# Two weight chunks in flight in place of three, in a streamed decoder trunk on eight cores

## The chip, the cores and the metric

The kernel runs on all 8 cores of one Trainium2 chip. The metric is the device time in microseconds of the slowest core, as a median of several executions. The cores exchange nothing: each computes its own 64 tokens and reads a full copy of the weights.

## What is computed

One inference step of a decoder trunk of two layers, model width 1024, in float32. A prompt of 256 tokens and 8 samples of 8 tokens go through the same weights. Of the reference, cut:

```
for i in range(DEPTH):                                            # DEPTH = 2
    f = swiglu(rmsnorm(h, g_f1_pre), w_f1_gate, w_f1_up, w_f1_down)   # 1024 -> 2816 -> 1024
    h = h + 0.5 * rmsnorm(f, g_f1_post)
    z = rmsnorm(h, g_mix_pre) @ w_in                              # one projection for three branches
    ya = (pooled means of a - a) @ pool_w * pool_scale            # windows 2, 4, 8, 16
    yb = bg * causal_dwconv3(cg * v)
    yc = silu(layernorm(causal_dwconv31(ga * sigmoid(gg))))
    m = sum over branches of sigmoid(gate_b) * (y_b @ w_out_b)
    h = h + rmsnorm(m @ w_o, g_mix_post)
    f = swiglu(rmsnorm(h, g_f2_pre), w_f2_gate, w_f2_up, w_f2_down)
    h = h + 0.5 * rmsnorm(f, g_f2_post)
    h = h + rmsnorm((p[i] @ w_ple_proj) * sigmoid(rmsnorm(h, g_ple_pre) @ w_ple_gate), g_ple_post)
return rmsnorm(h, g_final), and the last rows of the three branches' inputs
```

Each core has 64 tokens (in the first layer's early phases 32 more, the halo that the convolution looks back on), so every weight is used for few tokens and all weights have to be read once.

## The kernel before

All weights are laid out in advance as one stream of 210 chunks in the order of use. A chunk is 128 partitions of 2048 float32 (8 KB each, 1 MB together): four blocks of 512 columns. In SBUF there is a ring of 15 chunk slots, `raw` (`RING = 15`, line 170).

SyncE runs one loop over the chunks (lines 442 to 461). For chunk c it waits at line 453 until an earlier chunk has landed in full, namely `c - FLIGHT` with `FLIGHT = 3` (line 173). `landed(c)` (line 365) is the semaphore of the chunk's slot: a DMA adds 16 to it, one for each DMA engine that is done. At line 455 it waits, from chunk 15 on, until TensorE is done with the chunk that had the slot before (`chunk_done`). Then line 461 issues the chunk's DMA. The last chunk goes in two halves (lines 458 and 459). Between them SyncE issues a few other loads at fixed places of the loop: `p_raw` at c = 15 (line 445), and in each layer, eight chunks ahead of the mixing phase, `hist` and `pw` (lines 450 and 451, 752 KB and 256 KB), which have no wait for a landing. After the loop SyncE stores half of y (line 463).

ScalarE issues the loads of the start (x, the halo, the parameters) and the stores of the states on its own queue.

TensorE takes the chunks in the same order (`blocks(c)`, line 526): it waits for `landed(c)`, multiplies each block with the tokens' activations into PSUM, and adds one to `chunk_done`. In between it does the transposes, statistics and small products that the phases need. VectorE, ScalarE and GpSimd follow at fixed chunk counts (`JOBS`, with `evict`, `turn` and `use` steps). The operand of the first products, `xb`, is made by VectorE from x and the parameters (line 1011).

Of the kernel before, what the change touches and what calls it, by code (L numbers as in the profile page):

```python
# [169 lines left out]
RING = 15  # L170


FLIGHT = 3

WARM = dict(squares=4, rms=4)

# [54 lines left out]
def build(nc, x, x_halo, par, rows_dram, p, pool_w, hist_dram, stream, y, states):  # L231
    with ExitStack() as ctx:
# [132 lines left out]
        def landed(c):  # L365
            return raw_in[c % RING], 16 * (c // RING + 1)
# [74 lines left out]
        def _(sp):  # L441
            for c in range(NCHUNK):
                if c == RING:
                    sp.dma_start(p_raw[:, :, :, :], p.rearrange("p (l k t) -> p l k t", l=DEPTH, t=MAIN)).then_inc(p_in, 16)
                for L in range(DEPTH):
                    if c == MIX0[L] - 8:
# [4 lines left out]
                        sp.dma_start(pw[:, :, :], pool_w.rearrange("p (l g d) -> p l g d", l=DEPTH, d=P)[:, L]).then_inc(pw_in, 16)  # L451
                if c >= FLIGHT:
                    sp.wait_ge(*landed(c - FLIGHT))  # L453
                if c >= RING:
# [968 lines left out]
```

## Time and profile before

| | |
|---|---|
| median of 3 runs | 678.11 us (675.47 to 678.17) |
| the profiled execution | 677.77 us |
| its span on the slowest core (core 7) | 676.2 us |
| spans of the eight cores | 673.8 to 676.2 us |
| HBM read | 223.15 MB per core |
| busy: TensorE, VectorE, ScalarE, GpSimd | 520.0, 95.7, 78.1, 74.4 us |
| DMA engines, mean share of the weight queue | 97.0% |

The span is from the first to the last instruction of a core; the rest of the execution's time lies around it. TensorE's busy time comes from modelled ends of pipelined matmuls. A DMA share of 1.00 means that each of the 16 DMA engines had a packet open all the time; how fast the packets went is told by the GB/s beside it.

### The profile page before, as it was taken

What the parts mean: (1) busy time and instruction counts of PE and PEld (TensorE: products, weight loads), DVE (VectorE), ACT (ScalarE), POOL (GpSimd) and SP (SyncE); (2) the same over time, 40 slices, a digit from 0 to 9 for tenths busy, and PEclk for the clock granted to TensorE, in tenths of its full rate; (3) what the DMA queues carried; (4) which work ended last, traced back from release to release, by engine and by line L of the source; (5) the groups of instructions that cost most, each with busy time, mean ns of one, the idle gap of its engine ahead of it and who ended that gap; (6) DMA issues with size and microseconds to landing.
All of it is one profiled execution on the core that took longest, in us unless ns stands there. A gap on an engine that the chain in (4) does not pass through costs nothing.

```text
span 676.2 us, 7550 instructions; the slowest of 8 cores (673.8 to 676.2 us)
## 1 busy us (share of the span) xinstructions
PE 520.0 (77%) x2602; PEld 183.1 (27%) x2602; DVE 95.7 (14%) x233; ACT 78.1 (12%) x167; POOL 74.4 (11%) x113
## 2 busy tenths in 40 slices
PE   0999999799989896676886765777767677676665
PEld 0223242322333432222332222232222132222222
DVE  0001100201631101000110100010531110000013
ACT  1011120102210110100111010002120010100001
POOL 1000000003570000000000000002580000000001
PEclk9999999989999999999999999899999999999998
DMA  8999999999999999999999999999999999999995
GB/s 242 346 340 342 338 309 334 346 345 344 316 341 348 343 344 328 344 337 348 341 332 334 341 342 329 344 335 336 337 346 347 341 333 342 342 347 343 341 335 216
DMA packets 32112, 225.45 MB, mean 333 GB/s; under 512 B 3577, under 2 KB 3961, under 8 KB 5323
## 3 DMA queue, kind: packets, MB, share of 16 engines
q1 hardware_dynamic: 31248, 222.54, 97.0%
q10 hardware_dynamic: 827, 2.43, 1.0%
q8 instruction: 22, 0.36, 0.2%
q14 instruction: 15, 0.12, 0.1%
HBM read 223.15 MB, written 1.80 MB: 333 GB/s over the span
## 4 chain that ended last, share of the span: by engine, by line
DMA 97%; issue 1%; DVE 0%; SPq 0%; PE 0%; POOL 0%; ACT 0%; DVEq 0%; ACTq 0%; POOLq 0%
DMA raw<-in_stream 97%; PE ps L520 0%; SPq L453 0%; SPq L455 0%; DVE z L1098 0%; POOL rms L1187 0%; DVE part L1080 0%; SPq L461 0%; DVE fg L1082 0%; ACT fg L842 0%; DVE z L1084 0%; DVE var L1090 0%; DVE var L1002 0%; DVE var L1092 0%; DVEq L952 0%
## 5 line engine op out<-in xcount | busy, mean ns | idle before, releaser
L539 PE MATMUL ps<-raw,xb 128*64 128x512 f32 (+1 forms) x1216 | 280.0, 588 | 69.8 <-DMA raw<-in_stream 62.5
L539 PEld LDWEIGHTS ps<-raw,xb 128*64 128x64 f32 x1216 | 84.6, 138 | 232.1 <-issue 228.5
L539 PE MATMUL ps<-raw,mid_main 128*64 128x512 f32 x352 | 87.2, 616 | 37.6 <-DMA raw<-in_stream 37.4
L1187 POOL TENSOR_TENSOR rms<-var,minus_half 128x1 f32<-128x1 f32 (+1 forms) x22 | 12.9, 588 | 545.6 <-DVE var L1002 544.6
L539 PEld LDWEIGHTS ps<-raw,mid_main 128*64 128x64 f32 x352 | 24.8, 139 | 94.1 <-issue 93.9
L959 DVE TENSOR_TENSOR gs<-ps,sig 128x256 f32<-128x256 f32 (+1 forms) x24 | 9.7, 403 | 253.3 <-ACT sig L792 253.3
L1214 POOL TENSOR_TENSOR prod<-cseg,pars 128x496 f32<-128x496 f32 x32 | 36.8, 1180 | 5.8 <-DVE cc L1109 5.3
L559 PE MATMUL ps<-raw,xh 128*32 128x512 f32 (+1 forms) x288 | 37.1, 593 | 0.0
L758 ACT ACTIVATE z<-ps,rms 128x512 f32<-128x512 f32 (+1 forms) x30 | 19.8, 660 | 131.5 <-PE ps L539 97.6
L539 PE MATMUL ps<-raw,ys 128*64 128x512 f32 x96 | 22.4, 597 | 6.1 <-DMA raw<-in_stream 6.1
L1109 DVE TENSOR_REDUCE cc<-prod 128x16 f32<-128x496 f32 x32 | 21.0, 667 | 24.5 <-POOL prod L1214 24.4
L792 ACT ACTIVATE sig<-ps 128x256 f32<-128x256 f32 (+1 forms) x28 | 10.3, 369 | 119.4 <-PE ps L569 119.2
L1035 DVE TENSOR_TENSOR fg<-ps,gain 128x512 f32<-128x512 f32 x6 | 4.2, 692 | 131.9 <-ACT xm L848 131.9
L569 PE MATMUL ps<-ident,z 128*128 128x128 f32 x112 | 18.8, 288 | 0.0
L848 ACT ACTIVATE xm<-ps 128x512 f32<-128x512 f32 x6 | 3.6, 598 | 127.4 <-PE ps L539 101.8
L639 PE MATMUL ps<-ident,ht 128*128 128x128 f32 x32 | 6.7, 304 | 15.0 <-DMA ht<-in_x 9.1
L569 PEld LDWEIGHTS ps<-ident,z 128*128 128x128 f32 x112 | 11.7, 141 | 22.9 <-issue 22.9
L539 PE MATMUL ps<-raw,xm 128*64 128x512 f32 x64 | 14.6, 597 | 2.8 <-DMA raw<-in_stream 1.6
L631 PE MATMUL ps<-ident 128*128 128x128 f32 x112 | 16.1, 286 | 0.0
L631 PEld LDWEIGHTS ps<-ident 128*128 128x128 f32 x112 | 13.6, 191 | 5.7 <-issue 5.7
L559 PEld LDWEIGHTS ps<-raw,xh 128*32 128x32 f32 x288 | 5.9, 109 | 28.7 <-issue 28.3
L881 ACT ACTIVATE gain<-ps 128x512 f32<-128x512 f32 x9 | 5.4, 598 | 69.2 <-PE ps L656 69.2
(134 smaller groups left out, 229.6 us busy)
## 6 DMA issues: line engine op xcount, KB each, us to landing
raw<-in_stream SPq DMA_DIRECT2D x209, 1024.0 KB, 9.1
hist<-in_hist SPq DMA_DIRECT2D x2, 752.0 KB, 11.0
raw<-in_stream SPq DMA_DIRECT2D x2, 512.0 KB, 8.9
out_states<-kept ACTq DMA_DIRECT2D x1, 752.0 KB, 3.3
out_states<-hist ACTq DMA_DIRECT2D x1, 752.0 KB, 4.6
pw<-in_pool_w SPq DMA_DIRECT2D x2, 256.0 KB, 11.8
pars<-in_par ACTq DMA_DIRECT2D x1, 316.5 KB, 14.4
ht<-in_x ACTq DMA_DIRECT2D x1, 256.0 KB, 7.9
```

Source lines behind the costliest of these rows:

```text
L539: mm = pe.matmul(acc(b.q, slice(MAIN * tile, MAIN * (tile + 1)), to), stationary(j, b.k), chunk(c, cols), start=b.start, stop=b.stop, skip ...
L559: mm = pe.matmul(hacc(b.q, slice(at, at + HALO), to), s, chunk(c, cols), start=b.first_pair, stop=b.last_pair, skip_group_check=True)
L569: mm = pe.transpose(fm(q)[:, k, :], z[:, n % 2, k * P:(k + 1) * P], ident[:, :])
L631: pe.matmul(acc(q, slice(0, P), slice(0, P)), ident[:, :], ident[:, :], start=True, stop=True, skip_group_check=True)
L639: mm = pe.transpose(ps[:, TURNB, k * P:(k + 1) * P], src[:, k * P:(k + 1) * P], ident[:, :])
L758: act.activation(z[:, n % 2, cols], acc(q, slice(0, P), cols), ACT.Copy, scale=scale).then_inc(z_ready, 1)
L792: act.activation(parts(sig, q), right(q) if j.ph == "glu" else left(q), f).then_inc(sig_ready, 1)
L881: act.activation(gain[:, n % GBUF, :], ps[:, TURNB, 0:BANK], ACT.Copy).then_inc(gain_ready, 1)
L959: after(step(dve.tensor_tensor(g, left(q), parts(sig, q), ALU.mult)))
L1109: dve.tensor_reduce(cc[:, u // PARTS, first:first + MAIN // PARTS], prod[:, n % 2, :].rearrange("p (w k) -> p w k", k=CK), AXIS.X, ALU.add ...
L1187: pool.tensor_tensor(rms[0:rows, r:r + 1], var[0:rows, r:r + 1], minus_half[0:rows, :], ALU.pow).then_inc(rms_ready, 1)
L1214: pool.tensor_tensor(prod[:, n % 2, :].rearrange("p (s r k) -> p s r k", r=SLEN, k=CK), src, w, ALU.mult).then_inc(prod_ready, 1)
```

## The change

One constant is changed. A chunk's request then waits for the landing of the second-last chunk, so that at most two chunks are requested and not yet landed, where it was three.

```
-FLIGHT = 3
+FLIGHT = 2
```

It is used in one place only:

```
                if c >= FLIGHT:
                    sp.wait_ge(*landed(c - FLIGHT))
```

The ring of 15 slots, the wait on `chunk_done`, the order of all DMAs on SyncE's queue and the work of the other engines are the same.

## Rows read from the trace of the kernel before

**Rows 1.** The page: busy time, weight queue, chain that ended last, issues (us to landing).

```profile
PE 520.0 (77%) x2602; PEld 183.1 (27%) x2602; DVE 95.7 (14%) x233; ACT 78.1 (12%) x167; POOL 74.4 (11%) x113
...
q1 hardware_dynamic: 31248, 222.54, 97.0%
...
DMA 97%; issue 1%; DVE 0%; SPq 0%; PE 0%; POOL 0%; ACT 0%; DVEq 0%; ACTq 0%; POOLq 0%
...
raw<-in_stream SPq DMA_DIRECT2D x209, 1024.0 KB, 9.1
```

**Rows 2.** Waits of SyncE's queue and of TensorE: total us, times, longest us.

```profile
SPq L453 <- DMA raw<-in_stream: 559.2, 207, 7.1
...
PE ps L539 <- DMA raw<-in_stream: 108.5, 103, 5.3
```

**Rows 3.** Chain of waits from 283 to 293 us: start us, us, what.

```profile
283.29 9.07 DMA raw<-in_stream
292.36 0.02 issue
...
292.48 8.91 DMA raw<-in_stream
```

**Rows 4.** Stretches, last columns clock, DMA share, GB/s: cores 7, 0, 6.

```profile
190.00:400.00 210.00, 161.09 (x755) 59.78 (x750) 25.09 (x61) 19.73 (x41) 12.65 (x30) 0.99 1.00 341
...
400.00:655.00 255.00, 179.53 (x825) 65.46 (x821) 35.72 (x82) 24.14 (x51) 32.53 (x43) 0.98 1.00 340
...
400.00:655.00 255.00, 181.65 (x824) 65.84 (x821) 35.86 (x82) 23.80 (x50) 32.64 (x43) 0.97 1.00 340
```

**Rows 5.** Stretches of 5 us on core 7, same columns.

```profile
265.00:270.00 5.00, 3.66 (x18) 1.16 (x14) 0.85 (x2) 0.39 (x1) 0.00 (x0) 1.00 1.03 301
...
280.00:285.00 5.00, 3.80 (x18) 1.15 (x16) 0.84 (x2) 0.39 (x1) 0.00 (x0) 1.00 1.02 369
```

**Rows 6.** The start: first request in SyncE's timeline, then stretches, same columns.

```profile
1.07 0.39 SPq L461 DMA_DIRECT2D raw<-in_stream  x1
...
1.00:2.00 1.00, 0.00 (x0) 0.00 (x0) 0.17 (x2) 0.00 (x0) 0.50 (x3) 1.00 0.00 0
2.00:2.50 0.50, 0.00 (x0) 0.00 (x0) 0.00 (x0) 0.00 (x0) 0.50 (x2) 1.00 0.50 82
...
3.00:3.50 0.50, 0.00 (x0) 0.00 (x0) 0.00 (x0) 0.00 (x0) 0.50 (x4) 1.00 0.72 233
...
4.00:5.00 1.00, 0.00 (x0) 0.00 (x0) 0.00 (x0) 0.00 (x0) 0.00 (x0) 1.00 1.06 346
```

**Rows 7.** The stream's end: stretches on core 7, then cores 2 and 3.

```profile
663.00:665.00 2.00, 2.00 (x10) 0.57 (x8) 0.00 (x0) 0.00 (x0) 0.00 (x0) 1.00 0.85 342
...
664.00:664.50 0.50, 0.50 (x4) 0.17 (x2) 0.00 (x0) 0.00 (x0) 0.00 (x0) 1.00 0.84 344
...
665.00:665.50 0.50, 0.50 (x4) 0.00 (x0) 0.00 (x0) 0.00 (x0) 0.00 (x0) 1.00 0.14 41
...
666.00:666.50 0.50, 0.17 (x2) 0.20 (x4) 0.00 (x0) 0.50 (x1) 0.00 (x0) 1.00 0.08 33
...
662.00:663.00 1.00, 1.00 (x8) 0.35 (x4) 0.00 (x0) 0.00 (x0) 0.00 (x0) 1.00 0.77 299
...
662.00:663.00 1.00, 1.00 (x6) 0.40 (x6) 0.00 (x0) 0.00 (x0) 0.00 (x0) 1.00 1.01 414
```

**Rows 8.** Timeline: SyncE's next two requests, VectorE's xb, TensorE's first products.

```profile
8.83 0.33 SPq L461 DMA_DIRECT2D raw<-in_stream  x1
...
14.31 0.33 SPq L461 DMA_DIRECT2D raw<-in_stream  x1
...
16.69 0.76 DVE L1011 TENSOR_TENSOR xb<-ps,pars 128x256 f32<-128x256 f32 x2 [15.35 <-DMA pars<-in_par]
18.18 3.68 PE L539 MATMUL ps<-raw,xb 128*64 128x512 f32 x8
```

**Rows 9.** SyncE's timeline at the first layer's side loads (the first of two).

```profile
77.19 0.85 SPq L450 DMA_DIRECT2D hist<-in_hist  x1
```

## The prediction

> **What bounds the kernel now.** I read the page's head first. Of the 676.2 us span TensorE is busy 520 us, and nothing else comes near; but that is not the bound. The queue rows say that packets of the weight stream's queue (q1, fed by SyncE) filled 97.0% of the time of all 16 DMA engines, and the chain that ended last is 97% "DMA raw<-in_stream" [rows 1]. The kernel reads 210 chunks of 1 MB, and the time is the time of that reading plus a short start and end. The waits of SyncE tell how the queue is fed: 207 waits at line 453, one for each chunk from the fourth on, 559.2 us in all; no wait at line 455 (for a free slot of the 15) is listed [rows 2]. So TensorE never holds the stream up: it is TensorE that waits for chunks, 108.5 us in 103 waits [rows 2].
>
> The chain of waits shows one link of this loop: a chunk asked for at 283.29 lands 9.07 us later, at 292.36, and the next chunk of that chain is asked for at 292.48 [rows 3]. So landing to next request costs 0.12 us, and three chunks pass in 9.07 + 0.12 = 9.19 us: one in about 3.1 us (over the long stretches 1.0486 MB / 340 GB/s = 3.08 us). A chunk's 9.1 us [rows 1] is therefore almost all queueing behind the two before it.
>
> The long stretches settle what the engines do: DMA share 1.00 and 341 GB/s over 210 us of core 7, and 340 on cores 0 and 6 over 255 us [rows 4]. A share of 1.00 tells that each engine always has a packet open, not that it runs at its own pace: at about the same share, 5 us moved 301 GB/s once and 369 another time [rows 5].
>
> **What the change does to the sum, part by part.** It alters one number: the request for chunk c waits for the landing of c-2, not c-3. No transfer is added or taken away. 208 requests wait (c from 2) in place of 207; a wait and its issue cost what they did, 0.12 us and 0.33 us on SyncE, which is idle otherwise. Queued behind the waiting instruction on SyncE are line 455's wait, the two side loads of each layer (lines 450 and 451), the load at line 445 and at the very end the store of y. All of them move later by at most one chunk, 3.1 us; the side loads are asked for eight chunks ahead of the mixing phase, some 25 us, so nobody meets this. Line 455 waits less, as requests come later.
>
> What is paid is cover. Before, when a chunk landed, two more stood in the queue, 6.2 us of work for every engine; now one stands there, 3.1 us for the average engine. The request must turn into packets before an engine runs dry. TensorE, busy 77% [rows 1] and with 15 slots before it, gets the chunks in the same order and only feels the mean rate.
>
> Step 1, how late new packets come. From landing to request 0.12 us [rows 3]. From request to first bytes: the first chunk is asked for at 1.07; until 2.00 the share is 0.00, in 2.00 to 2.50 it is 0.50, in 3.00 to 3.50 it is 0.72, and from 4.00 it is full [rows 6]. So the first engines get work 0.9 to 1.4 us after the request, the last up to 2.9 us, though this start also carries ScalarE's loads. New packets thus reach engines from 1.05 to 3.0 us after the landing. I take 1.6 us (0.12 + 1.5) for all, nearer to the first engines, because half of them were at work by 2.5 us, and in the steady stream SyncE's requests stand alone.
>
> Step 2, when engines run dry. "Landed" means that the last of 16 engines is done; the others are ahead. How far shows only at the end of the stream, where nothing stands behind: share 0.84 at 664.0 to 664.5, 0.14 a microsecond later, and still 0.08 at 666.0 to 666.5 [rows 7]. From the first engine done to the last lie some 2.5 us. Take the engines' finishes as even over those 2.5 us: they finish the covering chunk between 0.6 and 3.1 us after the landing. With packets at 1.6 us the slowest engine never stops; those done between 0.6 and 1.6 us stop, 40% of them at the worst moment, and the mean stop is 1.0 x 1.0 / (2 x 2.5) = 0.20 us per engine and chunk. Times 208: 41.6 us, if a stopped engine's share is lost.
>
> Step 3, what of it is lost. In the last 2 us with much in flight (663 to 665) a share of 0.85 moved 342 GB/s, as much as 1.00 does in the long stretches [rows 4, 7]; in 664.0 to 664.5 it is 344 / 0.84 = 409 GB/s per full share. And in one microsecond core 3 ran at 414 with share 1.01 while core 2 stood at 0.77 [rows 7]. So an open packet goes faster when fewer are open: what 16 engines share is bounded elsewhere, and 340 / 409 = 0.83 of them suffices. Up to 17% may stop for free. If a core has this to itself, its 40% exceeds the 17% for (0.40 - 0.17) x 2.5 = 0.575 us of each chunk, and 0.23 x 0.575 / 2 = 0.066 us is lost: 13.8 us in all. If a neighbour with its own rhythm takes up the slack, the mean of the two stands at (0.40 + 0.064) / 2 = 0.23, over the line by 0.06 for 0.3 us: 0.009 us per core's landing, two landings a chunk, 0.018 x 208 = 3.7 us. Engines that stop also lose their lead and have less to stop for in the next round, which takes off some more; I take 3 us. The ends for the range: 0 and 13.8, and 41.6 if nothing is taken up. A gain is not excluded either (third rival).
>
> The HBM Reference of the Trainium skill (Specifications) gives two cores of a pair some 358 GB/s each when both stream; the 340 GB/s measured agrees with a bound of that kind, and by it the loss would be 0 and the time 678. Against this change speaks the same skill's DMA: Bandwidth & Descriptors (Anatomy of one DMA), which puts a DMA's fixed cost at about 2.0 us; counted wholly from landing to new packets, as an estimate, it would stop 60% of the engines at once, and the sum would be some 40 us, about 719. The start's rows, with half of the engines at work 0.9 to 1.4 us after the request, speak for less.
>
> Step 4, where cover is enough anyway. At the start the third chunk is asked for at the landing of the first, 8.71 us (the fourth chunk's request at 8.83 less 0.12) and no longer right behind the second. The second lands at 14.19 (14.31 less 0.12) [rows 8], so it covers 5.5 us; nothing is lost, and TensorE begins only at 18.18 because its operand xb waits for the parameters [rows 8]. At each layer's side loads (752 and 256 KB) 1 MB more is queued ungated [rows 9], so there the queue is as deep as before. The 9 us after the last landing stay.
>
> **The sum.** The profiled execution took 677.77 us with a span of 676.2; the median of the runs is 678.11. 678.11 + 3 = 681 us.
>
> **Rivals.** (a) The slack is not shared between cores, or packets come later than 1.6 us: 13.8 us, 692; with 0.20 us and nothing taken up, 719. For it: the start's last engines needed up to 2.9 us; the tail's fast microseconds were ones in which every core drained. Against: the even 340 on three cores [rows 4]. (b) Faster. Place: the moments after a landing, about 1 us of 3.1, in which fewer packets are open. Core 2 and core 3 moved 299 + 414 = 713 GB/s between them in such a microsecond against 2 x 340 [rows 4, 7]. If the memory serves a thinner crowd 5% better for a third of the time, the stream gains 1.6%: about 10 us, 668. It decides if that gain exceeds 0.018 us a chunk plus whatever stops are not taken up. Against: the same share of 1.00 gave both 301 and 369 with an unchanged queue depth [rows 5], so speed varies for other reasons. (c) The change does nothing since some other wait is last: line 453 is the wait that ends last at each chunk, so it must act; but acting and costing nothing gives 678.
>
> **How the numbers follow.** A measurement of this kernel tells about 0.5% (3.4 us) from no change. The forecast with a cost of 0 to 3.4 us, (c) included, has 0.45. (a) has 0.38 (0.31 around 692 and below, 0.07 for 700 and more). (b) has 0.17. So faster 0.17, same 0.45, slower 0.38. The likeliest case's own range is 676 to 682; the 8-in-10 range reaches up to 696, which leaves 0.10 above, and down to 671, which leaves 0.08 below.
>
> **What would show it.** The median from request to landing must fall from 9.1 to about 6.3 us (two chunks in 2 x 3.1). Waits at line 453: 208 or so. If step 2 is right, the DMA share of the long stretches falls from 1.00 to 0.94 to 0.97; if step 3 is right, GB/s there stays at 338 or more with that lower share. A rate of 333 or less with a share near 0.93 shows (a). A share unchanged at 1.00 shows that the engines' spread is smaller than step 2 takes or that packets come sooner. A rate above 343 shows (b). I would be wrong in kind if the share falls below 0.9, or if waits at line 455 appear.

## The result: 752 us, 11% slower

The changed kernel takes 752.07 us (median of 4 runs, 750.53 to 754.81) against 676.84 us for the kernel before in the same set: a ratio of 1.1105, 95% interval 1.1083 to 1.1127. The profiled execution took 751.85 us, its slowest core (core 6) has a span of 750.3 us, and the other cores 740.8 to 748.5. All eight cores lose alike. The forecast was 681 us, within a range of 671 to 696. Executions in which one die of the chip ran slower than the other, or that lay over 1.5% above the fastest (here the one of 754.81), are left out of every ratio below, and of the times of the halves by partitions.

The page of the kernel after, the lines that answer to [rows 1]:

```profile
PE 531.7 (71%) x2602; PEld 185.8 (25%) x2602; DVE 94.7 (13%) x233; ACT 77.9 (10%) x167; POOL 74.1 (10%) x113
...
GB/s 253 301 308 303 281 289 312 300 307 311 297 313 297 293 307 271 300 310 296 297 322 318 300 302 280 299 301 316 311 300 301 319 322 310 308 310 311 303 315 226
...
q1 hardware_dynamic: 31248, 222.54, 90.9%
...
DMA 97%; issue 1%; SPq 1%; DVE 0%; PE 0%; POOL 0%; ACT 0%; DVEq 0%; ACTq 0%; POOLq 0%
...
raw<-in_stream SPq DMA_DIRECT2D x209, 1024.0 KB, 6.8
```

The same row of GB/s of the kernel before:

```profile
GB/s 242 346 340 342 338 309 334 346 345 344 316 341 348 343 344 328 344 337 348 341 332 334 341 342 329 344 335 336 337 346 347 341 333 342 342 347 343 341 335 216
```

The bytes and packets are the same and the chain is the same stream, 97%. But the queue's packets fill 90.9% of the engines' time and not 97.0%, and each of the 40 slices but the first and the last moves fewer GB/s than before: the loss is spread over all chunks, not in one stage. The waits, against [rows 2] (SyncE, then TensorE):

```profile
SPq L453 <- DMA raw<-in_stream: 637.5, 208, 7.6
...
PE ps L539 <- DMA raw<-in_stream: 174.9, 126, 6.0
```

208 waits as counted beforehand, and TensorE now waits 66 us longer for chunks. The chain between 282 and 298 us, against [rows 3] (start us, us, what):

```profile
282.66 6.79 DMA raw<-in_stream
289.45 0.02 issue
...
289.57 8.12 DMA raw<-in_stream
297.69 0.02 issue
```

A link is now two chunks long: 6.79 + 0.12 = 6.91 us, 3.46 us a chunk. The stretches, against [rows 4] (last columns clock, DMA share, GB/s; core 6 twice, then core 4):

```profile
190.00:400.00 210.00, 142.46 (x648) 52.55 (x645) 23.06 (x55) 18.33 (x38) 15.55 (x32) 0.98 0.91 300
...
430.00:730.00 300.00, 192.83 (x868) 69.48 (x863) 36.01 (x85) 25.47 (x54) 32.21 (x43) 0.97 0.94 306
...
430.00:730.00 300.00, 198.69 (x879) 70.99 (x876) 37.69 (x88) 25.62 (x54) 33.29 (x44) 0.96 0.95 307
```

The second row serves for the sum. At 306 GB/s a chunk takes 1.0486 MB / 306 = 3.43 us, where it took 3.08: 0.34 us more, times 208 is 71 of the 75 us. Of the 3.43 us, 6% or 0.206 us is time in which engines stand without a packet. The other 0.94 x 3.43 = 3.22 us is time with packets open, and it too is longer than 3.08, by 0.14 us. Open packets moved at 306 / 0.94 = 326 GB/s per full share, slower than the 340 of before, where the forecast had up to 409.

The pages give the same split over the whole span. Packets of this queue were open for 0.909 x 750.3 = 682 us, where it was 0.970 x 676.2 = 656, and for the rest, 68 us in place of 20, an engine had none. So of the 74 us that the span grew by, 48 are engines standing and 26 are slower packets.

### The profile page after: what moved, and what is told of

Read it like the earlier page. It is cut to its first block, busy times and chain, and to the rows that moved or that the text cites. A ratio compares the mean times of both kernels' runs of the same rounds, so it can differ in the third digit from the quotient of the medians.

```text
span 750.3 us, 7551 instructions; the slowest of 8 cores (740.8 to 750.3 us)
## 1 busy us (share of the span) xinstructions
PE 531.7 (71%) x2602; PEld 185.8 (25%) x2602; DVE 94.7 (13%) x233; ACT 77.9 (10%) x167; POOL 74.1 (10%) x113
## 3 DMA queue, kind: packets, MB, share of 16 engines
q1 hardware_dynamic: 31248, 222.54, 90.9%
## 4 chain that ended last, share of the span: by engine, by line
DMA 97%; issue 1%; SPq 1%; DVE 0%; PE 0%; POOL 0%; ACT 0%; DVEq 0%; ACTq 0%; POOLq 0%
DMA raw<-in_stream 97%; SPq L453 0%; SPq L455 0%; PE ps L520 0%; DVE z L1098 0%; POOL rms L1187 0%; DVE part L1080 0%; DVE fg L1082 0%; ACT fg L842 0%; SPq L461 0%; DVE z L1084 0%; DVE var L1090 0%; DVE var L1002 0%; DVE var L1092 0%; DVEq L952 0%
## 5 line engine op out<-in xcount | busy, mean ns | idle before, releaser
L539 PE MATMUL ps<-raw,xb 128*64 128x512 f32 (+1 forms) x1216 | 284.9, 594 | 110.3 <-DMA raw<-in_stream 104.2
L539 PE MATMUL ps<-raw,mid_main 128*64 128x512 f32 x352 | 89.2, 629 | 52.4 <-DMA raw<-in_stream 52.1
L539 PE MATMUL ps<-raw,xm 128*64 128x512 f32 x64 | 16.5, 656 | 5.2 <-DMA raw<-in_stream 3.9
L539 PEld LDWEIGHTS ps<-raw,ys 128*64 128x64 f32 x96 | 6.9, 136 | 30.4 <-issue 30.4
```

The lines of the kernel that those rows point to most:

```text
L539: mm = pe.matmul(acc(b.q, slice(MAIN * tile, MAIN * (tile + 1)), to), stationary(j, b.k), chunk(c, cols), start=b.start, stop=b.stop, skip ...
```

## The experiments

Three theories stood against each other. Theory 1: what counts is the work that still stands behind a landing (the cover), against the time until a new request's packets come. Theory 2: the number of requests in the queue. Theory 3: the bytes in flight. (In the text ahead of the first run theory 2 is another one: new packets come as early as the forecast had it, and each packet is slower when fewer are queued. Ahead of the two deeper queues theory 3 means the requests in flight, each of them a chunk.) The edits of FLIGHT are whole; those of the halves and of the 2 MB requests are cut, and what is left out of them are the semaphores for each landing, TensorE's waits on them and the handling of the last chunk.

**One chunk in flight.**

```
-FLIGHT = 3
+FLIGHT = 1
```

> One constant: FLIGHT = 1, a chunk is asked for only when the one before has landed in full. Nothing stands behind a landing, so this measures a chunk's whole lone round: request, first packets, 1 MB, last landing. Theory 1 (cover): a lone chunk takes about 2.6 us for its bytes at full engine speed plus some 2.1 us that one chunk of cover could not hide, 4.7 to 5.2 us a chunk, so 210 x 4.9 + 25 = about 1055 us (1010 to 1120), median from request to landing about 4.8 us, the DMA share near 0.65. Theory 2 (the round trip is the 1.6 us of the forecast, and the loss of 75 us comes from something else, as a slower transfer of each packet when fewer are queued): 0.12 + 1.5 + 3.1 = 4.2 us at most, below 920 us.

Measured: 1099.24 us (one run; before 678.5), 4.9 us from request to landing, DMA share 0.60 in the long stretches. The total and the time to landing are those of theory 1; the other side's total, below 920 us, falls. A round without cover costs (1099.24 - 678.5) / 209 = 2.01 us a request. What a round consists of is seen in half microseconds of core 1, from a request at 407.54 us (last columns clock, DMA share, GB/s; the share counts a packet where it starts, so a window of long packets can pass 1 and the next one is too low). The request and its landing stand in the chain, the first line (start us, us, what):

```profile
407.54 4.95 DMA raw<-in_stream
...
407.50:408.00 0.50, 0.44 (x2) 0.32 (x4) 0.00 (x0) 0.00 (x0) 0.00 (x0) 0.50 0.00 0
408.00:408.50 0.50, 0.50 (x4) 0.06 (x2) 0.00 (x0) 0.00 (x0) 0.00 (x0) 0.50 0.11 16
408.50:409.00 0.50, 0.50 (x4) 0.20 (x2) 0.00 (x0) 0.00 (x0) 0.00 (x0) 0.50 1.42 213
409.00:409.50 0.50, 0.50 (x4) 0.21 (x2) 0.00 (x0) 0.00 (x0) 0.00 (x0) 0.50 0.43 98
409.50:410.00 0.50, 0.50 (x3) 0.05 (x2) 0.00 (x0) 0.00 (x0) 0.00 (x0) 0.50 0.97 393
410.00:410.50 0.50, 0.50 (x4) 0.00 (x0) 0.00 (x0) 0.00 (x0) 0.00 (x0) 0.50 0.95 393
410.50:411.00 0.50, 0.50 (x2) 0.00 (x0) 0.00 (x0) 0.00 (x0) 0.00 (x0) 0.82 1.01 426
411.00:411.50 0.50, 0.03 (x2) 0.00 (x0) 0.00 (x0) 0.00 (x0) 0.00 (x0) 1.00 0.97 410
411.50:412.00 0.50, 0.00 (x0) 0.00 (x0) 0.00 (x0) 0.00 (x0) 0.00 (x0) 1.00 0.36 148
412.00:412.50 0.50, 0.00 (x0) 0.00 (x0) 0.00 (x0) 0.00 (x0) 0.00 (x0) 1.00 0.00 0
```

First packets come about 1 us after the request, as the forecast read from the start. Then follows a full microsecond (408.5 to 409.5) with packets open, mean share 0.92, and only 155 GB/s, and after it 393 to 426 GB/s. At the end no packet starts in the half microsecond ahead of the landing at 412.49.

The slow microsecond and the fast ones are not the engines' own doing alone. Core 0 in the same microseconds, if the spans of the two cores start together:

```profile
408.50:409.00 0.50, 0.00 (x0) 0.00 (x0) 0.00 (x0) 0.00 (x0) 0.00 (x0) 1.00 1.04 442
409.00:409.50 0.50, 0.00 (x0) 0.00 (x0) 0.00 (x0) 0.00 (x0) 0.00 (x0) 1.00 0.97 410
...
410.00:410.50 0.50, 0.16 (x2) 0.19 (x4) 0.00 (x0) 0.00 (x0) 0.00 (x0) 1.00 0.00 0
```

Core 0 moves 442 and 410 GB/s while core 1 is slow, and nothing while core 1 is fast. In this run the GB/s of cores 0 and 1, 2 and 3, 4 and 5, 6 and 7 go against each other (a correlation, which is -1 for full opposition, of -0.67 to -0.73 over half microseconds from 190 to 400 us; any other two cores of the run -0.49 to 0.55, and any two in the kernel before -0.16 to 0.13). A core whose engines are more than half open moves 400 GB/s per full share while its neighbour's share is below 0.3, and 271 while it is above 0.9. Of 296 starts in that stretch, the 51 beside a standing neighbour (share below 0.34) have 289 GB/s per full share in their first microsecond, the others 169. So most of the slow start goes with the neighbour's traffic. It also costs nothing in all: the chunk's shares above add up to 3.1 us, as much as a chunk takes in the kernel before, and the 2.01 us are engines without packets (0.40 of a round of some 5 us).

**Four and fifteen in flight.** `FLIGHT = 4` and `FLIGHT = 15`.

> One constant: FLIGHT = 4. Theory 1 (cover): three chunks in flight already leave 6.2 us of work behind a landing, more than the slowest supply of new packets takes, so a fourth gains nothing: 677 us within 0.5%, median from request to landing about 12.2 us. Theory 3 (the more requests stand in the queue, the better the memory is used, each one less costing more than the last): a further gain, 660 to 670 us.

> FLIGHT = 15, which leaves the ring's free slots as the only limit. Theory 1 (cover): 677 us within 0.5%, unless the long queue delays the side loads. Theory 3: 655 to 668 us. It also shows whether a deep queue costs something, which three chunks would then avoid: in that case more than 680 us.

Four: 679.75 us, ratio 1.0019 (1.001 to 1.0028). Fifteen: 682.63 us, ratio 1.0059 (1.0042 to 1.0076). The issue lines of the two pages:

```profile
raw<-in_stream SPq DMA_DIRECT2D x209, 1024.0 KB, 12.3
```

```profile
raw<-in_stream SPq DMA_DIRECT2D x209, 1024.0 KB, 33.2
```

More depth only lengthens the queue (12.3 and 33.2 us to landing). Three chunks are enough, theory 3 in this form falls, and fifteen cost a little, 0.6% where theory 1 allowed 0.5%.

**Halves of every row.** Each chunk as two DMAs of 512 KB, each half with its own landing, a half waiting for the half that stands FLIGHT halves before it. The edit with six:

```
-FLIGHT = 3
+FLIGHT = 6
-                if c >= FLIGHT:
-                    sp.wait_ge(*landed(c - FLIGHT))
...
+                for part in range(2):
+                    if 2 * c + part >= FLIGHT:
+                        sp.wait_ge(*landed_half(2 * c + part - FLIGHT))
+                    at = slice(part * CW // 2, (part + 1) * CW // 2)
+                    sp.dma_start(chunk(c, at), stream[c, :, at]).then_inc((raw_in if part else raw_first)[c % RING], 16)
```

Six halves are the control, four and three the same with another FLIGHT.

> Each chunk is asked for as two DMAs of 512 KB (halves of every row), each with its own landing, and a half waits for the landing of the sixth half before it: at most 3 MB in flight as in the kernel before, 2.5 MB of it still standing when a landing lets the next one go. It is the control for the three runs with fewer halves. Theory 1 (cover) and theory 2: 677 us within 1%, unless rows of 4 KB are slower in themselves, which would show as a full DMA share with less GB/s.

> As the run with six halves of every row (715 us, DMA share 1.00): a half now waits for the fourth before it, 2 MB at most in flight as after the change, 1.5 MB (4.9 us at that run's pace) behind a landing. Theory 1 (what counts is the work behind a landing against about 2 us until new packets come): few engines stop, 715 to 730 us. Theory 3 (bytes in flight): 11% over 715, 790 us.

> A half of every row waits for the third before it: three DMAs in flight, 1.5 MB at most, 1 MB (3.3 us) behind a landing. Theory 1: 770 to 800 us, the loss of the change over again, with the DMA share near 0.93. Theory 2 (three requests must stand in the queue, whatever their size): 715 us. Theory 3: 830 us and more.

Measured: six 715.51 us (ratio 1.055, 1.0531 to 1.057), four 750.73 (1.1059, 1.1019 to 1.11), three 862.07 (1.2716, 1.268 to 1.2753). The stretch from 430 to 650 us of six, four and three in turn (last columns DMA share, GB/s):

```profile
430.00:650.00 220.00, 154.28 (x655) 53.70 (x655) 33.09 (x74) 21.30 (x44) 31.85 (x42) 0.95 1.00 319
```

```profile
430.00:650.00 220.00, 150.50 (x635) 52.72 (x635) 31.94 (x72) 20.93 (x43) 31.89 (x42) 0.93 0.99 305
```

```profile
430.00:650.00 220.00, 156.93 (x546) 51.83 (x547) 27.20 (x61) 19.00 (x39) 31.59 (x44) 0.74 0.90 262
```

The control missed its 677 us: with a full share of 1.00, requests of 512 KB in rows of 4 KB move 319 GB/s. Whether the rows or the number of requests make it slower is not shown. So the others are to be read against 715. The totals of theory 1 did not come out: three halves were not at 770 to 800, nor four at 715 to 730. Theory 3's "830 us and more" holds for three, but its 790 does not for four; it is settled by the last pair of runs below. The loss is best seen per request. Taking each run against its own set's kernel before, three halves lose (862.07 - 677.45) - (715.51 - 678.5) = 147.6 us over the control, in 417 waited requests: 0.354 us each. The change itself loses (752.07 - 676.84) / 208 = 0.362 us a request. Both have 1 MB behind a landing; one asks for 1 MB and the other for 512 KB at a time. I had scaled the loss with the bytes, and it goes with the requests. Four halves, 1.5 MB behind a landing, lose 36.3 / 416 = 0.087 us, at a share of 0.99: here the engines hardly stand, and it is the open packets that are slower. Theory 2 falls: three requests in the queue, and the largest loss of the three.

**Halves by partitions.** The same with `at = slice(part * P // 2, (part + 1) * P // 2)` and `raw[at, c % RING, :] <- stream[c, at]`, rows of 8 KB kept whole, meant as a cleaner control.

> Each chunk is asked for as two DMAs of 512 KB by partitions (rows of 8 KB kept whole), each half with its own landing; a half waits for the landing of the sixth half before it. Control for the next three: 3 MB at most in flight, 2.5 MB standing behind a landing. If the loss of the control before (halves of every row, 715 us) came from rows of 4 KB, this one is back at 678 us within 1%; if from the number of DMAs, it is at 715 again.

> As the control with six, but a half waits for the fifth before it: 2.5 MB at most in flight, 2 MB standing behind a landing, as much as with three whole chunks. Theory 1 (what counts is the work that stands behind a landing, against about 2 us until new packets come): as the control within 0.7%. Theory 3 (the more bytes in flight, the better): 2% slower than the control.

> A half waits for the fourth before it: 2 MB at most in flight, exactly as after the change, but 1.5 MB (4.6 us) standing behind a landing and not 1 MB (3.1 us). Theory 1: few engines run dry (the first at 4.6 - 2.5 = 2.1 us after the landing, when new packets come), so at most 2% over the control. Theory 3 (bytes in flight): 11% over the control, as after the change.

> A half waits for the third before it: three DMAs in flight, as in the kernel before, but 1.5 MB at most, and 1 MB (3.1 us) behind a landing, as after the change. Theory 1: 8 to 13% over the control. Theory 2 (three requests must stand in the queue, whatever their size): as the control. Theory 3 (bytes in flight): more than 15% over the control.

Measured: 943.0 (one execution), 960.3 (two), 988.7 and 1017.4 us. The control is 39% over the kernel before, and its four executions lie between 943 and 976 us, so the series answers another question. A stretch of the control:

```profile
190.00:400.00 210.00, 141.64 (x587) 46.42 (x587) 28.68 (x65) 20.83 (x42) 30.55 (x40) 0.88 1.02 243
```

The engines are full (1.02) at 243 GB/s; in the same stretch the other cores have 254 to 305. So DMAs that write 64 of the 128 partitions are slow here with all engines open, and the steps from six to three halves (2% to 3% each, as wide as the control scatters) part no theory. It is inconclusive for the change.

**Requests of 2 MB.** Two chunks in one DMA, a ring of 14 slots, two and one of them in flight:

```
-RING = 15
+RING = 14
...
+                if c % 2:
+                    continue
+                if c >= 2 * FLIGHT:
+                    sp.wait_ge(*landed(c - 2 * FLIGHT))
...
+                    sp.dma_start(raw[:, at:at + 2, :], stream[c:c + 2].rearrange("c p w -> p c w")).then_inc(pair, 16)
```

> Two requests in flight as after the change, but of 2 MB each (two chunks in one DMA, ring of 14 slots): 2 MB (6.2 us) behind a landing. Theory 1: no engine stops, the DMA share is 1.00 and the time is 678 us within 1%. Theory 2 (two requests in flight are too few for the queue): a loss at each of 105 requests in place of 210, half of the 75 us of the change, 715 us.

> One request of 2 MB in flight: nothing stands behind a landing, as in the run with one chunk in flight (1099 us), but 105 rounds in place of 210. If a round costs a fixed time on top of the bytes (theory 1: 5.1 us less the bytes' 2.6 to 3.1, so 2.0 to 2.5 us), the sum is 1099 less 105 x 2.0 to 2.5 = 836 to 889 us. If the loss grows with the bytes and not with the rounds, it stays near 1099.

Two of 2 MB: 683.88 us, ratio 1.0089 (1.0065 to 1.0112), and the share is full again:

```profile
190.00:400.00 210.00, 155.23 (x729) 58.74 (x727) 23.38 (x58) 19.28 (x40) 11.16 (x28) 0.98 1.00 336
```

Two requests in flight are thus nearly enough if each is large enough to cover the next one; 715 us would have spoken for theory 2. One of 2 MB: 906.07 us, (906.07 - 677.45) / 104 = 2.20 us a request, close to the 2.01 us of one chunk in flight. Without cover a request costs about 2 us whatever its size; half as many requests cost half as much, though 906 lies above the 836 to 889 that were expected.

**Cover and bytes in flight parted.** Whole chunks again, `FLIGHT = 2`, but only every second (or third) request waits, and two (three) chunks are then asked for at once:

```
-                if c >= FLIGHT:
+                if c >= FLIGHT and c % 2 == 0:
```

> FLIGHT = 2, but only every second request waits: when chunk c-2 has landed, c and c+1 are asked for together. Up to 3 MB are in flight, as in the kernel before, yet at each wait only 1 MB stands behind the landing, as after the change; there are 105 such moments in place of 208. Theory 1 in its new form (each waited request loses what its cover sets, 0.35 us at 1 MB): 678 + 105 x 0.35 = 715 us (705 to 722). Theory 3 (what counts is the bytes in flight): 678 us within 1%.

> As the run before it, but only every third request waits, and three chunks are asked for together: up to 4 MB in flight, 1 MB behind each landing that is waited for, 70 such moments. Theory 1 in its new form: 678 + 70 x 0.35 = 702 us (695 to 708). Theory 3: 678 us within 1%.

Measured: 740.19 us (1.0932, 1.0895 to 1.097) and 727.41 us (1.0734, 1.0718 to 1.0751). The stretch from 190 to 400 us of both:

```profile
190.00:400.00 210.00, 151.84 (x673) 54.95 (x667) 24.10 (x57) 18.70 (x39) 14.67 (x31) 0.95 0.91 311
```

```profile
190.00:400.00 210.00, 154.19 (x673) 56.36 (x669) 24.15 (x57) 18.95 (x40) 14.83 (x32) 0.93 0.89 314
```

Theory 3 is out: with up to 3 and 4 MB in flight, as much as before and more, the engines still stand 9% to 11% of the time; at the moment of each waited request only 1 MB is left. Nor is it the mean of the bytes in flight: with threes it falls from 4 to 1 MB between two waits, before from 3 to 2, so that both have 2.5 MB if the stream drains evenly (an estimate), and threes lose 50 us. But my 0.35 us was too low for these too: 62.6 / 104 = 0.60 us for pairs, 49.9 / 69 = 0.72 us for threes. A waited request costs more when such moments are rarer. Engines that drift apart between two such moments and are pulled together at each would do that; this was not tried by itself and stays argued.

The losses per waited request, in us, whole chunks unless said:

| behind the landing | every request waits | rarer waits |
|---|---|---|
| 0 MB | 2.01 (1 MB requests), 2.20 (2 MB) | |
| 1 MB | 0.36; 0.35 (512 KB requests) | 0.60 (pairs), 0.72 (threes) |
| 1.5 MB | 0.09 (512 KB requests) | |
| 2 MB | 0.06 (2 MB requests: 6.4 us / 103) | |
| 3 MB, against 2 MB | +0.2% in all, no gain | |

How the span divides, in us, from the share of the weight queue on each run's page (share x span, and the rest):

| run | packets open | none open |
|---|---|---|
| before | 656 | 20 |
| after the change | 682 | 68 |
| one in flight | 651 | 447 |
| pairs | 648 | 90 |
| threes | 644 | 82 |
| six halves | 695 | 19 |
| four halves | 718 | 26 |
| three halves | 759 | 103 |

With one in flight, pairs and threes all of the loss is engines without a packet, and the open packets give back 5 to 12 us. After the change, and in four and three halves against six, they are slower in addition. The reason stays open: packets that are slower when little stands behind them, and slow first packets of engines that stop for a moment beside a streaming neighbour, would both do it. Four halves, with 23 us of slower packets and 7 us of standing, are the sharpest case.

## Why the prediction was wrong

- **The bound, and what the change touches**: right. The stream sets the time before and after, 208 waits, nothing behind SyncE's wait suffered, no wait at line 455, and the loss lies in the whole stream.
- **Step 1, packets 1.6 us after a landing**: not far off. With one chunk in flight the first packets come 0.12 + 0.9 us after the landing; in the one start of the changed kernel that can be seen alone (last section) it is 0.12 + 1.8 us. The forecast lacked that the landing comes after the last packet: the last ones with one in flight start by 411.9 and take about 0.3 us, so some 0.3 us of the cover (an estimate) is gone when the landing is seen at 412.49.
- **Step 2, mean stop of 0.20 us, 41.6 us in all**: near in size, with 48 us over the whole span. The share of the long stretches was 0.91 to 0.95 over the eight cores, at and below the lower end of the 0.94 to 0.97 given for it. The even spread of 2.5 us that it was worked out from was read off a drain and not measured in the stream, so part of this is luck.
- **Step 3, the others take it up, 3 us remain**: this is the step that failed. I let nearly all of the 41.6 us be given back, since "an open packet goes faster when fewer are open". In all, nothing was given back: open packets were slower by 26 us, on top of the 48 us of standing, so that 74 us came where 3 were forecast. The mechanism that I named is there: from 190 to 400 us of the changed kernel a core with more than half of its engines open moves 369 GB/s per full share while its neighbour's share is below 0.6, and the neighbours' rates go against each other (correlation -0.29 to -0.47). But it has only 320 while the neighbour's share is above 0.9, which is the case most of the time, and in the kernel before it had 341 there. The rows that Step 3 rested on [rows 7] are a drain, with most cores at their end; they say how fast a packet can go and not what two streams keep that stop and start. Why open packets are slower beside a full neighbour than before stays open.
- **Step 4, start and side loads**: nothing in the measured sum contradicts it; 71 of 75 us are in the loss of the stream.
- **The rivals**: slower had 0.38, and within it 0.07 for 700 us and more. The price named there, 719 us with nothing taken up, is Step 2's term alone, and it lacked the slower packets. That (a) was held off by "the even 340 on three cores" was an argument from a bound that the trace did not show to be the memory's: it only shows engines that never run dry.

The rule that spoke against the change stands in the Trainium skill, DMA: Bandwidth & Descriptors (Anatomy of one DMA): a fixed cost of about 2.0 us for one DMA, measured there with GpSimd issuing. The 2.01 and 2.20 us that a request without cover costs here, with SyncE issuing, agree with it. The forecast set it aside for the faster reading of the start. Its "some 40 us" from that rule are rather 48 us when worked as in Step 3, an estimate with the 60% that it gave: (0.60 - 0.17) x 2.5 x 0.43 / 2 = 0.23 us a chunk, times 208. The HBM Reference of the Trainium skill (Specifications) gives about 358 GB/s for each core of a pair that streams. The 340 of before agree with a bound of that kind, but engine time lost below it was not free, as 306 GB/s show.

## What to carry to other kernels

A wait for a landing is paid per request and by cover: the bytes that still stand in the queue at that moment must last until the new request's packets come, for the engine that is furthest ahead and not for the average. Here 3.1 us of cover were too little for a round that costs 2 us without any, and 6.2 us were enough as two 1 MB requests and within 1% as one of 2 MB. A tail in which transfers drain says how fast a packet can go; it says nothing of how much a stream that stops and starts gives back. And before a slow microsecond is put down to a core's own engines, the neighbouring core's row for the same microsecond is worth a look.

## What the runs showed that was not expected

One engine can be far behind all the others. After the change, on core 6, between two landings (last columns DMA share, GB/s):

```profile
294.50:295.00 0.50, 0.00 (x0) 0.00 (x0) 0.00 (x0) 0.00 (x0) 0.00 (x0) 1.00 0.80 328
...
295.50:296.00 0.50, 0.50 (x4) 0.24 (x5) 0.00 (x0) 0.00 (x0) 0.00 (x0) 1.00 0.04 16
296.00:296.50 0.50, 0.50 (x5) 0.18 (x3) 0.00 (x0) 0.00 (x0) 0.00 (x0) 1.00 0.08 33
296.50:297.00 0.50, 0.50 (x4) 0.00 (x0) 0.00 (x0) 0.00 (x0) 0.00 (x0) 1.00 0.08 33
297.00:297.50 0.50, 0.50 (x4) 0.25 (x3) 0.00 (x0) 0.00 (x0) 0.00 (x0) 1.00 0.59 66
297.50:298.00 0.50, 0.50 (x6) 0.33 (x6) 0.00 (x0) 0.00 (x0) 0.00 (x0) 1.00 1.03 164
```

For 1.5 us a share of 0.04 to 0.08 is busy, about one engine of 16. SyncE's next request stands in its timeline at 295.36:

```profile
295.36 2.77 SPq L461 DMA_DIRECT2D raw<-in_stream  x2
```

So the chunk before had landed only just ahead of that, when the other engines had nearly no packets left, and this engine still had its share of the next chunk to do, which landed at 297.69 (chain above). The other engines stood until packets of the new request started at about 297.2, 1.8 us after it. That link took 8.12 us where the one before took 6.79. The slow half microsecond at its end, 164 GB/s at a full share, again has a streaming neighbour; core 7 in 296.00 to 296.50 and in 297.50 to 298.00:

```profile
296.00:296.50 0.50, 0.50 (x4) 0.27 (x3) 0.00 (x0) 0.00 (x0) 0.00 (x0) 1.00 0.94 393
...
297.50:298.00 0.50, 0.00 (x0) 0.00 (x0) 0.40 (x2) 0.00 (x0) 0.00 (x0) 1.00 0.96 377
```

The shape of a DMA can cost more than the wait under study. At a full DMA share, on the slowest core of each run, 512 KB over 64 partitions move 243 to 252 GB/s, 512 KB in rows of 4 KB over all partitions 319 to 326, and whole chunks of 8 KB rows 340. Why a DMA over half of the partitions is so slow was not tried.
